# Three norms ahead of the second block's projections put into one block of instructions

### What does this kernel compute?

```python
def rmsnorm(x, g):
    xf = x.astype(jnp.float32)
    y = xf * lax.rsqrt(jnp.mean(xf * xf, axis=-1, keepdims=True) + EPS)
    return (y * g.astype(jnp.float32)).astype(x.dtype)

x = rmsnorm(x, final_norm_g)                                           # ends first_block
hc = modulate(rmsnorm_2(ctx, norm_mix[l]), csh_a, csc_a)               # h * (1 + scale) + shift
hx = modulate(rmsnorm_2(x, norm_mix[l]), sh_a, sc_a)
# project_tokens(hc, ...) and project_tokens(hx, ...) follow; x itself is the residual of the block
```

### Which lines change?

The three calls are replaced by one block, `phase_second_norms`. ScalarE makes the squares of `x` and of `x * g1` (the gain of the first norm) from the same input, and TensorE sums both. The mean of squares of the first norm's result is computed as the second sum times `1/D` times the square of the first reciprocal root. The context's squares are made and summed in the same block. VectorE still writes the first norm's result to `xT`, then the scaled second result and the scaled context; ScalarE adds the shifts.

```diff
--- before.py
+++ after.py
@@ -2624,6 +2624,99 @@
                 K.stream.issue(sp)
 
 
+def phase_second_norms(K, cT):
+
+
+
+    nc = K.nc
+    g1 = K.v("final_g")
+    gain, shift = K.gain[2][:, 0, :], K.mod[2][:, 0, 0:8]
+    cgain, cshift = K.gain[2][:, 2, :], K.mod[2][:, 1, 0:8]
+    with ExitStack() as ctx:
+        s = K.signals("snorm")
+
+        def sb(name, shape):
+            return ctx.enter_context(nc.sbuf_tensor(f"snorm_{name}", shape, F32))
+
+        sq = sb("sq", [P, KT, L])
+        sg = sb("sg", [P, KT, L])
+        sc = sb("sc", [P, KT, L])
+        ms = sb("ms", [P, 3, L])
+        root = sb("root", [P, 3, L])
+        inv = sb("inv", [P, 3, L])
+        t = sb("t", [P, 2, L])
+        with nc.Block() as block:
+            @block.scalar
+            def _(act):
+                for k in range(KT):
+                    act.activation(sq[:, k, :], K.xT[:, k, :], ACT.Square).then_inc(s("sq"), 1)
+                for k in range(KT):
+                    act.activation(sg[:, k, :], K.xT[:, k, :], ACT.Square, scale=g1[:, k:k + 1]).then_inc(s("sg"), 1)
+                act.wait_ge(s("ms"), 1)
+                act.activation(root[:, 0, :], ms[:, 0, :], ACT.Sqrt).then_inc(s("root"), 1)
+                act.wait_ge(K.second_in, 32)
+                for k in range(KT):
+                    act.activation(sc[:, k, :], cT[:, k, :], ACT.Square).then_inc(s("sc"), 1)
+                act.wait_ge(s("ms2"), 1)
+                act.activation(root[:, 1, :], ms[:, 1, :], ACT.Sqrt).then_inc(s("root2"), 1)
+                act.wait_ge(s("msc"), 1)
+                act.activation(root[:, 2, :], ms[:, 2, :], ACT.Sqrt).then_inc(s("rootc"), 1)
+                for k in range(KT):
+                    act.wait_ge(s("y"), k + 1)
+                    act.activation(K.hT[:, k, :], sq[:, k, :], ACT.Identity, bias=shift[:, k:k + 1])
+                for k in range(KT):
+                    act.wait_ge(s("yc"), k + 1)
+                    act.activation(cT[:, k, :], sc[:, k, :], ACT.Identity, bias=cshift[:, k:k + 1])
+
+            @block.tensor
+            def _(pe):
+                for bank, src, name in ((0, sq, "sq"), (1, sg, "sg"), (2, sc, "sc")):
+                    for k in range(KT):
+                        pe.wait_ge(s(name), k + 1)
+                        mm = pe.matmul(K.ps[:, bank, 0:L], K.a("ones"), src[:, k, :], start=(k == 0), stop=(k == KT - 1))
+                    mm.then_inc(s("sum"), 1)
+
+            @block.vector
+            def _(dve):
+                link = Link(dve, s("chain"))
+                dve.wait_ge(s("sum"), 1)
+                dve.tensor_scalar(ms[:, 0, :], K.ps[:, 0, 0:L], 1.0 / D, EPS, ALU.mult, ALU.add).then_inc(s("ms"), 1)
+                dve.wait_ge(s("root"), 1)
+                link(dve.reciprocal(inv[:, 0, :], root[:, 0, :]))
+                link(dve.tensor_tensor(t[:, 0, :], inv[:, 0, :], inv[:, 0, :], ALU.mult))
+                dve.wait_ge(s("sum"), 2)
+                link(dve.scalar_tensor_tensor(out=t[:, 1, :], in0=K.ps[:, 1, 0:L], scalar=1.0 / D, in1=t[:, 0, :],
+                                              op0=ALU.mult, op1=ALU.mult))
+                dve.tensor_scalar(ms[:, 1, :], t[:, 1, :], 1.0, EPS, ALU.mult, ALU.add).then_inc(s("ms2"), 1)
+                dve.wait_ge(s("sg"), KT)
+                for k in range(KT):
+                    x1 = dve.scalar_tensor_tensor(out=K.xT[:, k, :], in0=K.xT[:, k, :], scalar=g1[:, k:k + 1],
+                                                  in1=inv[:, 0, :], op0=ALU.mult, op1=ALU.mult)
+                link(x1)
+                dve.wait_ge(s("root2"), 1)
+                link(dve.reciprocal(inv[:, 1, :], root[:, 1, :]))
+                for k in range(KT):
+                    dve.scalar_tensor_tensor(out=sq[:, k, :], in0=K.xT[:, k, :], scalar=gain[:, k:k + 1],
+                                             in1=inv[:, 1, :], op0=ALU.mult, op1=ALU.mult).then_inc(s("y"), 1)
+                    if k == 0:
+                        dve.wait_ge(s("sum"), 3)
+                        dve.tensor_scalar(ms[:, 2, :], K.ps[:, 2, 0:L], 1.0 / D, EPS, ALU.mult, ALU.add)\
+                            .then_inc(s("msc"), 1)
+                dve.wait_ge(s("rootc"), 1)
+                link(dve.reciprocal(inv[:, 2, :], root[:, 2, :]))
+                for k in range(KT):
+                    dve.scalar_tensor_tensor(out=sc[:, k, :], in0=cT[:, k, :], scalar=cgain[:, k:k + 1],
+                                             in1=inv[:, 2, :], op0=ALU.mult, op1=ALU.mult).then_inc(s("yc"), 1)
+
+            @block.gpsimd
+            def _(pool):
+                K.clear_old(pool)
+
+            @block.sync
+            def _(sp):
+                K.stream.issue(sp)
+
+
 def second_mixer(K, A):
     nc = K.nc
     with ExitStack() as ctx:
@@ -2637,9 +2730,7 @@
             cT = sb("cT", [P, KT, L], early)
             pads.append(cT)
             phase_second_load(K, A, cT, pads)
-            phase_norm(K, "final1", K.xT, K.xT, K.v("final_g"), None)
-            phase_norm(K, "xnorm", K.xT, K.hT, K.gain[2][:, 0, :], K.mod[2][:, 0, 0:8])
-            phase_norm(K, "cnorm", cT, cT, K.gain[2][:, 2, :], K.mod[2][:, 1, 0:8], arrived=(K.second_in, 32))
+            phase_second_norms(K, cT)
             phase_project(K, "sproj", second_projections(K, B, pads), K.ada_project, 2)
             phase_shape(K, B, pads, lf)
         C0, mB = sb("C0", [P, 2 * MH, VW]), sb("mB", [P, 2 * MH])
```

### What did one profiled run look like?

How to read it: one execution, slowest core, us unless ns; L and a number is a source line. 1 busy time by engine, 2 the same in 40 slices (tenths; PEclk the granted TensorE clock), 3 DMA queues, 4 the chain that set the end, 5 groups by cost and what they waited for, 6 DMA issues and landing times. The chain is left out here.

```text
span 2574.7 us, 33036 instructions
## 1 busy us (share of the span) xinstructions
PE 2231.8 (87%) x13846; PEld 1496.7 (58%) x13847; DVE 730.0 (28%) x1350; ACT 440.9 (17%) x925; POOL 0.2 (0%) x4
## 2 busy tenths in 40 slices
PE   3966899979987998989988889988978956989997
PEld 2755788867875443444423244324447845678886
DVE  3555222344632120011212120112123247422112
ACT  1222100012322111111121211121121122211001
POOL 0000000000000000000000000000000000000000
PEclk9988999989997999999999999999988959579998
DMA  7434466644531976869899999799963620013440
GB/s 288 166 123 147 162 243 240 229 163 161 161 104 68 355 276 216 305 217 352 287 352 397 408 375 348 252 407 374 354 217 131 231 82 1 1 65 114 156 156 17
DMA packets 221679, 559.96 MB, mean 217 GB/s; under 512 B 12752, under 2 KB 111824, under 8 KB 212048
## 3 DMA queue, kind: packets, MB, share of 16 engines
q1 hardware_dynamic: 214528, 547.26, 58.8%
q10 hardware_dynamic: 6992, 10.29, 1.2%
HBM read 556.47 MB, written 1.05 MB: 217 GB/s over the span
## 5 line engine op out<-in xcount | busy, mean ns | idle before, releaser
L1491 PE MATMUL ps<-hT,ring 128*128 128x256 f32 x1408 | 319.1, 386 | 15.5 <-PEq L368 13.7
L1491 PEld LDWEIGHTS ps<-hT,ring 128*128 128x128 f32 x1408 | 272.5, 194 | 55.4 <-issue 14.4
L1837 PE MATMUL ps<-ring,experts_xg 128*32 128x256 f32 x4608 | 269.2, 385 | 28.7 <-issue 15.7
L2039 DVE TENSOR_TENSOR experts_h<-experts_h,experts_u 128x1024 f32<-128x1024 f32 (+1 forms) x64 | 67.0, 1088 | 673.5 <-ACT experts_h L2001 673.5
L1837 PEld LDWEIGHTS ps<-ring,experts_xg 128*32 128x32 f32 x4608 | 157.7, 111 | 134.2 <-issue 38.7
L1830 PE MATMUL ps<-ring,experts_xg 128*64 128x512 f32 (+1 forms) x768 | 167.5, 578 | 39.8 <-DMA ring<-in_moe_w 20.5
L669 PE MATMUL ps<-hT,ring 128*128 128x256 f32 (+1 forms) x704 | 149.1, 400 | 40.2 <-DMA ring<-in_w_in 26.5
L1844 PE MATMUL ps<-ring,experts_xg 128*128 128x512 f32 x352 | 157.9, 601 | 15.8 <-issue 12.5
L1894 PE MATMUL ps<-ring,experts_hT 128*32 128x512 f32 x1152 | 170.0, 593 | 0.0
L1504 PE MATMUL ps<-ffn_h,ring 128*128 128x256 f32 x704 | 160.7, 382 | 0.0
L669 PEld LDWEIGHTS ps<-hT,ring 128*128 128x128 f32 (+1 forms) x704 | 116.3, 183 | 69.1 <-DMA ring<-in_w_in 27.9
(11 more groups left out here) (395 smaller groups left out, 2352.4 us busy)
## 6 DMA issues: line engine op xcount, KB each, us to landing
ring<-in_moe_w SPq DMA_DIRECT2D x336, 1024.0 KB, 6.5
ring<-in_ada_w SPq DMA_DIRECT2D x48, 1024.0 KB, 5.4
ring<-in_w_in SPq DMA_DIRECT2D x33, 1024.0 KB, 5.3
ring<-in_ffn_w SPq DMA_DIRECT2D x33, 1024.0 KB, 9.5
ring<-in_w_ada SPq DMA_DIRECT2D x24, 1024.0 KB, 7.1
ring<-in_w_up SPq DMA_DIRECT2D x22, 1024.0 KB, 5.0
ring<-in_w_out SPq DMA_DIRECT2D x12, 1024.0 KB, 5.9
ring<-in_w_down SPq DMA_DIRECT2D x11, 1024.0 KB, 4.7
```

Source lines behind the costliest of these rows:

```text
L1491: mm = pe.matmul(up(i, j), w[:, k, (i % CT) * P:(i % CT + 1) * P], K.hT[:, k, :], start=(k == 0), stop=(k == KT - 1))
L1837: mm = pe.matmul(K.ps[32 * j:32 * j + 32, 4 + r // 2, (r % 2) * 256:(r % 2 + 1) * 256], xg[:, k, 32 * t:32 * t + 32], w[:, kk, 256 * c:256 ...
L2039: v = dve.tensor_tensor(h[:, T, 0:w_], h[:, T, 0:w_], u_sb[:, T, 0:w_], ALU.mult)
```

### How long did it take before?

| what | value |
|---|---|
| time, median of 3 runs | 2583.71 us (2572.59 to 2588.66) |
| time of the profiled execution | 2576.95 us |
| span of the profiled execution | 2574.7 us |
| TensorE matmul (PE) busy | 2231.8 us, 87% of the span |
| VectorE (DVE) busy | 730.0 us, 28% |
| ScalarE (ACT) busy | 440.9 us, 17% |
| three norms, 1907.52 us (first square) to 1946.39 us (first product of the projections) | PE busy 17.51 us of the 40 us from 1906 to 1946 |

### What was predicted before the run?

No engine was taken as full in the norms, a chain of waiting steps; TensorE bounds the projections behind. The new chain's steps summed to a projections start at 1934.8 us, not 1946.39, 11.6 us less: 2572 us, range 2563 to 2581.

### Did it help?

The kernel now needs 0.97% less time.

The changed kernel took 2553.57 us (median of 4 runs, 2543.35 to 2562.68) against 2583.81 us of the kernel before in the same session (4 runs): the ratio is 0.9903, with a 95% interval of 0.9876 to 0.9930, so about 25 us less (the two medians themselves lie 30.2 us apart; gains in this document go by the ratio). Timed two more times, each against 17 runs of the kernel before, it gave 0.9928 (0.9905 to 0.9951) and 0.9895 (0.9861 to 0.9929); the mean of the three ratios is 0.9909, or 23.5 us of 2580 us.

A forecast was written before the change was run, and what follows sets the result against it.

The forecast's parts named there:

- Projections bound by TensorE, so a gain ahead of them is kept: Projections behind the norms: TensorE runs without a gap, so what the norms save moves the rest of the kernel forward unchanged.
- The stretch shortens by 11.6 us: Norms ahead of the projections: the projections start at 1934.8 us and not at 1946.39, 11.6 us less.
- TensorE's sum of the second norm's squares: New norm block: the second sum follows the first on TensorE, takes 6.06 us, ends at 1919.3, and VectorE waits for it.
- this case, up to 2.5 us: New norm block: if TensorE's clock were higher, the second sum would end up to 2.5 us earlier.
- From there to the first product: Rest of the block: xT write 3.25, second reciprocal 1.75, scaled tiles 3.7, third reciprocal and tiles 5.0, shift and boundary 0.8 us.
- The old length taken as one number: Norms of the kernel before: the projections' start was taken from the profile rows as 1946.39 us, with no spread given.
- The strongest way to no gain, a lower clock for all of the first 96 products: Projections' start: longer TensorE quiet makes them 36.4 us, not 23.76; time 2585 us; no chance of its own given.
- Nothing outside the stretch changes, and the range is the scatter of the runs: Rest of the kernel: moves forward unchanged; the range 2563 to 2581 us is mostly the scatter of the runs.

### Why was the prediction right in its direction and wrong in its size?

The prediction was 2572 us, within 2563 to 2581; the time was 2553.57 us (a second timing gave 2564.17 us, inside the range, and a third 2555.37). The main cause of the gain is the stretch ahead of the projections, from the first square of the norms to the first product of the projections: three norms, one behind the other, became one block in which squares and sums run beside VectorE's passes. It took 38.87 and 41.20 us in two traces of the kernel before and 24.89, 24.89 and 24.88 us in three of the changed one, 14.0 to 16.3 us less. With eight further VectorE steps at the end of the block, 13.85 us in the trace, and nothing else changed, the kernel went from 0.9909 of the old time (mean of three comparisons, 23.5 us) to 0.9971, so the stretch carries about 16 of the 23.5 us (9 to 23 by the intervals, an estimate).

Two steps of the prediction failed: one term of its sum was too large by 2.4 us, and everything outside the stretch was put at nothing. The second took the time out of the range: with the measured 14.0 to 16.3 us in place of 11.6 the forecast would have been 2567 to 2570 us, still inside it.

- **Projections bound by TensorE, so a gain ahead of them is kept.** Right. They ran without a gap, and took 123.1 to 123.2 us in all eight traces.
- **The stretch shortens by 11.6 us.** Mis-sized: 14.0 to 16.3 us. The failed term is TensorE's sum of the second norm's squares, taken at the 6.06 us of the old second norm, where the granted clock was 0.61. In the new block it took 3.62 us right behind the first (3.72 us), at a granted clock of 1.00; the prediction had named this case, up to 2.5 us, but left it out of its sum. So VectorE's pass over the first norm's result started 10.4 us after the first square and not 12.8. From there to the first product the prediction had 14.5 us, and the trace has 14.5. What set the pace ahead of that pass was not the sum either but ScalarE, with sixteen squares and the load of its function table (1.28 us) in front of the first root; the prediction had not named it.
- **The old length taken as one number.** The 38.87 us belong to one trace. In a second trace of the kernel before the three sums took 19.84 us and not 17.51, and the stretch 2.33 us more. The new block does not follow the first sum so: with one of 5.15 us it was still 24.88 us long, since ScalarE had not ended its squares sooner. No trace of the changed kernel has a slow second sum. The Trainium skill, "TensorE: Matmul & The Clock Gate" (Part 1: The HAM clock gate), says that the monitor behind the clock runs freely, so that the same kernel shows different numbers of slow matmuls from run to run; the traces agree, with 5.24 us (granted clock 0.70) and 6.56 us (0.56) for the same first sum in two runs of the kernel before.
- **The strongest way to no gain, a lower clock for all of the first 96 products.** It did not come: these 96 matmul records (48 products) took 23.40 us, 23.76 before, after 11.36 us of idle TensorE and not 6.85, and 23.23 us after 25.12 us of idle TensorE in the padded kernel.
- **Nothing outside the stretch changes, and the range is the scatter of the runs.** Wrong for the changed kernel: of its 23.5 us (19 to 28 by the three intervals, an estimate) the stretch gives at most 16.3. The other new kernels show this less surely. The padded one, its stretch 0.1 to 2.5 us shorter than the old one in two traces, stayed 0.29% (7.5 us) under the kernel before, with an interval of 0.06 to 0.52%, while the kernel before against itself came out at 1.000 (0.998 to 1.002). With the context's norm alone in its own phase the kernel gained 13.4 us, where its stretch gives 6.8 to 9.1. The norms do not start sooner in the changed kernel (1908.5 to 1913.2 us against 1907.5 and 1908.9). Behind them the traces differ by more than 1.3 us only in the recurrence and the window attention: together 151.6 and 155.2 us in the kernel before, 149.1 to 151.5 us in five of the six traces of new kernels, and 129.5 us in one of the changed kernel, whose window attention ran at a granted clock of 0.77 and not 0.51. Four of the 16 runs of the changed kernel were under 2550 us, none of the 50 of the kernel before was under 2565; were those four all of this kind, they would bring its mean down by about 5 us, an estimate from 4 of 16 times 20.5 us. Why the clock differs there, and whether the change does it, stays open.

What part of the change did it: the context's squares, sum and mean inside the block are worth 7.2 us (with its norm put back in a phase of its own the stretch was 32.11 us). The two means from one input are worth little: with the second norm's squares made from the first norm's result, tile by tile behind VectorE, the stretch was 26.16 us, 1.3 us more, and even that came with a second sum of 5.41 us at a granted clock of 0.68. The gain is in the merging. Taking both means from one input puts eight squares (3.28 us) ahead of the first root and delays it by 2.4 us, adds 1.1 us of small VectorE steps, and gives back 4.1 us by needing no sum behind the first result.

### What carries over to other kernels?

Where several small phases stand one behind the other and each waits for every engine, look for independent ones that can share a block before looking for algebra: half of the shorter stretch was the context's norm, which depended on neither of the other two. When pricing a step on TensorE, ask which clock it will have in its new place, right behind other work or after a pause, and price it at both. When a gain is under 1% of the time, take the stretch from more than one trace and the time from many runs, and time a version padded to the old length and the old kernel against itself: here the padded version put about 16 us of the gain down to the stretch, and the second trace of the old kernel showed that its stretch alone varies by 2.3 us.

### What did the runs show of the hardware?

The window attention starts some 250 us behind the norms. With the first 8 matmul records of the next phase it took 53.0 us at a granted clock of 0.77 in one run of the changed kernel and 73.5 us at 0.51 in another run of it, 74.8 us at 0.50 in the kernel before; seven of eight traces had it at about 70 us or more. So a phase in which TensorE is busy for 97% of 74 us can stay at the lower of its two clocks all through, and one such phase can move a whole run by 20 us, more than the shorter stretch did. In the short one the granted clock was 1.00 from 2210.3 to 2230.3 us. The four runs of the changed kernel under 2550 us had a granted clock of 0.928 to 0.931 over the whole span, its other twelve 0.919 to 0.926. Only one of the four has a trace, so that all are of this kind was not shown.

ScalarE's table load took 1.28 us each of the 38 times in every trace. In the new block it started 0.02 us after the last of the sixteen squares, and the root 0.01 to 0.02 us behind it. The Trainium skill, "ScalarE: Activation LUTs" (What ACT_TABLE_LOAD costs), gives about 1.283 us for the load, which agrees, and about 2.66 us for a switch with the drain that goes with it; here 1.32 us passed between the squares and the root, and no such drain shows.
